# A hybrid layer on eight cores: memory, GDN and output weights used as whole float32 words, and a reordered end

## Chip, cores and metric

The kernel runs as one launch on the 8 cores of one Trainium2 chip (two dies of four cores). The metric is the device time of the slowest core in microseconds. The median of the runs of the kernel before is 408.36 us.

## What is computed

One layer for two groups of requests. The input projection h = x @ w_in gives the rows of a gated DeltaNet branch (GDN: q, k, v, two logits, output gate z), of a sliding-window attention, of a cross-attention into 256 memory tokens, and three gates of 1,024 channels. Then, in float32:

```python
S = S * exp(g_last) + k_decayed.T @ v_new                        # GDN, chunk by chunk
o_g = rms_norm(q @ S + qk @ v_new) * silu(z)
o_s = softmax(window scores, sink) @ v ; o_x = softmax(memory scores) @ mv
merged = sum(sigmoid(gate_b) * (branch_b @ w_branch[b]) for b in (g, s, x))
x = layer_norm(alpha * x + merged @ w_o)
y = layer_norm(alpha * x + square(relu(x @ w_up)) @ w_down)
```

x has 512 prompt rows and 8 streams of 16 rows. The final states, the convolution's end and the key and value caches are outputs too.

## The kernel before

Each core has 80 rows of its own: a chunk of 64 prompt rows and one stream of 16. For the GDN recurrence it also forms keys and values of a window of 512 prompt rows, its own last, and of its 16 stream rows.

**Weights** come as 144 loads of 128 x 1024 float32 (512 KB), in the order of `LOAD_ORDER`: v, q, k, z, window keys, values and queries, memory queries, memory keys and values, 24 gate loads, 12 branch loads (0 to 3 window, 4 to 7 memory, 8 to 11 GDN), 8 wo, 32 up, 32 down. SyncE (SP) issues them in that order on one queue into ring slots. A load waits until its slot's last reader is done; `slot_plan` says which. Sets of slots join the ring when other tensors in their place have died: one set at `FIRST_M` (ahead of branch 0, when the memory branch's output products are done), the last at `FIRST_LATE` (ahead of wo 7, which waits for `oi`, the GDN's within-block product).

**Split and whole loads.** Most loads are split: ScalarE (ACT) casts the high part of the words (`ring_high`, L1161, five buffers, up to `AHEAD` = 4 loads ahead), VectorE (DVE) subtracts it for the low part (`ring_low`, L1426, up to `LOW_AHEAD` = 3 ahead; GpSimd (POOL) does it for a few early ones), and TensorE (PE) makes three products (high by high, low by high, high by low) for each half of 512 columns (`product`, L475). The activations are split the same way, by `high_part` on ACT (L1349) and `low_part` on DVE (L1439). A load named in `WHOLE` (window keys, values and queries, memory queries) goes to PE straight from the ring as float32 (L488): no cast, no low part, only the wait for its arrival.

**Order of the work.** Each engine has its own program, written in the order in which it runs. `token_job` is a generator: one step is one load's products into a bank of PSUM, so that loads can be put between other work with `next`. In the stretch before the change's main place, the inversion of the blocks' triangular matrices (stages ut, y1, dt, du, y2, dv, uu, wt) is mixed with gate loads by `gate_steps`. Then follows the chain of eight state blocks (L861 on): PE's `ws` product (L868), DVE's new values, PE's state product `ds` (L884), DVE's `new_state`, each needing the one before. Between these PE takes two steps at a time of `side_work` by `aside`: the attentions' turned probabilities and output products (ow, ows, om, oms), the rest of the gate loads, the window branch loads.

I call what follows the chain the tail. On PE: the last state products (L884, and L889 for the stream), `oi`, memory branch loads, the turn of the normalised GDN rows (`ogt`, L916), GDN branch loads, the turns of the merged rows (`mtr`, L904), the wo loads, warm-up matmuls on a constant tile `still` (`keep_warm`, L524), the turns of the normalised x (`xtr`), then the MLP. `keep_warm` computes nothing that is used; its counts are `WARM_HEAD` and `WARM_EACH` at the start, `WARM_OG` ahead of `ogt`, `WARM_LN` behind wo. DVE multiplies branch results by gates into `merged` (`branch_out`, L1672, L1674), makes the layer norm (L1721 to L1737) and, in program order between these, low words: `result(stage, i, more)` first makes the low words up to `more` loads beyond the one that the stage needs (`ahead`), then waits for the stage.

## Time and profile before

| | us |
|---|---|
| three runs | 410.31, 407.97, 408.36 (median 408.36) |
| profiled execution | 410.49 |
| its span, core 3, the slowest | 408.6 |
| spans of cores 0 to 7 | 402.7, 404.2, 404.4, 408.6, 404.0, 401.2, 403.9, 404.7 |

The span goes from the first to the last instruction of the core. Busy times of an engine can overlap those of others; a matmul of two float32 operands has two records each in the trace. A granted clock of 1.00 stands for 2.4 GHz, 0.50 for 1.2 GHz, and a window's clock is a mean. The chain of waits lists, from the last instruction backwards, what each piece of work waited for.

### The profile page before, as it was taken

To read this page: it belongs to the slowest core of one execution; us is meant where nothing else is said; L and a number is where in the kernel's file an instruction comes from. 1 tells how busy PE (TensorE), PEld (TensorE's weight loads), DVE (VectorE), ACT (ScalarE), POOL (GpSimd) and SP (SyncE) were. 2 spreads that over 40 slices of the span, in tenths; PEclk is the share of its full clock that TensorE was granted. 3 is DMA by queue.
4 is the path that set the end of the run, shared out by engine and by line. 5 is a ranking of instruction groups with operands and counts; after the bars stand their busy time and mean duration, and the time that the engine had idled before them with its cause. 6 is when DMAs were issued, how large, how long until landed. Compare 5 with 4: busy or idle time off the path is not lost.

```text
span 408.6 us, 5883 instructions; the slowest of 8 cores (401.2 to 408.6 us)
## 1 busy us (share of the span) xinstructions
PE 381.0 (93%) x2235; PEld 286.0 (70%) x2235; DVE 292.5 (72%) x403; ACT 223.6 (55%) x368; POOL 58.2 (14%) x76
## 2 busy tenths in 40 slices
PE   6999799999999999999989999997798999999992
PEld 4898698786854987779878666665465666666661
DVE  2669968426466994283735878689886999998974
ACT  3554530359823933916442765545445888887750
POOL 2444743030352054000000000000000000000000
PEclk9799899999999889999969999999898999999998
DMA  7983821008727658553150699988583999999931
GB/s 205 345 228 141 247 70 45 2 4 245 267 69 219 208 150 241 200 174 115 53 201 8 207 300 322 288 300 283 197 269 131 296 321 319 351 348 323 340 146 32
DMA packets 26553, 83.85 MB, mean 205 GB/s; under 512 B 5491, under 2 KB 5731, under 8 KB 26397
## 3 DMA queue, kind: packets, MB, share of 16 engines
q1 hardware_dynamic: 24749, 79.38, 59.9%
q0 software_dynamic: 1776, 4.09, 3.9%
q8 instruction: 18, 0.29, 0.3%
q14 instruction: 10, 0.08, 0.1%
HBM read 82.03 MB, written 1.55 MB: 205 GB/s over the span
## 4 chain that ended last, share of the span: by engine, by line
PE 67%; DVE 15%; DMA 6%; ACT 4%; issue 4%; SPq 3%; DVEq 0%
PE psum L475 46%; PE psum L607 8%; DMA ring<-w_all 4%; DVE ring_low L1426 3%; DVE conv_acc L1454 2%; PE psum L884 2%; PE psum L868 2%; DVE sub_terms L1556 2%; PE psum L649 1%; PE psum L488 1%; DMA sub_n<-diag_n 1%; DVE sub_t L1557 1%; SPq L1020 1%; DVE conv_acc L1452 1%; SPq L993 1%
## 5 line engine op out<-in xcount | busy, mean ns | idle before, releaser
L1161 ACT CAST ring_high<-ring 128x1024 fp32r<-128x1024 f32 x131 | 135.6, 1053 | 60.3 <-PE psum L475 40.2
L1426 DVE TENSOR_TENSOR ring_low<-ring,ring_high 128x1024 fp32r<-128x1024 f32 x121 | 144.7, 1236 | 12.8 <-ACT ring_high L1161 11.6
L475 PE MATMUL psum<-x_parts_high,ring_high 128*128 128x264 f32 x112 | 32.8, 292 | 3.3 <-DVE ring_low L1426 2.9
L475 PE MATMUL psum<-x_parts_high,ring_low 128*128 128x264 f32 x112 | 32.5, 290 | 0.0
L475 PE MATMUL psum<-x_parts_low,ring_high 128*128 128x264 f32 x112 | 32.4, 290 | 0.0
L1058 POOL TENSOR_TENSOR ring_low<-ring,ring_high 128x1024 fp32r<-128x1024 f32 x10 | 25.5, 2551 | 31.6 <-ACT ring_high L1161 31.5
L475 PE MATMUL psum<-ring_high,x_T_high 128*80 128x512 f32 x64 | 26.0, 407 | 0.4 <-DVE x_T_low L1439 0.4
L475 PE MATMUL psum<-ring_low,x_T_high 128*80 128x512 f32 x64 | 25.8, 403 | 0.0
L475 PE MATMUL psum<-ring_high,x_T_low 128*80 128x512 f32 x64 | 25.7, 402 | 0.0
L475 PE MATMUL psum<-ring_high,hidden_T_high 128*80 128x512 f32 x64 | 25.2, 394 | 0.0
L475 PE MATMUL psum<-ring_low,hidden_T_high 128*80 128x512 f32 x64 | 25.1, 392 | 0.0
L475 PE MATMUL psum<-ring_high,hidden_T_low 128*80 128x512 f32 x64 | 25.1, 392 | 0.0
L475 PEld LDWEIGHTS psum<-x_parts_high,ring_high 128*128 128x128 f32 x112 | 21.8, 195 | 3.8 <-DVE ring_low L1426 3.4
L475 PEld LDWEIGHTS psum<-x_parts_low,ring_high 128*128 128x128 f32 x112 | 21.8, 195 | 0.0
L475 PEld LDWEIGHTS psum<-x_parts_high,ring_low 128*128 128x128 f32 x112 | 21.7, 194 | 0.0
L475 PE MATMUL psum<-ring_high,x_own_high 128*80 128x512 f32 x48 | 19.9, 414 | 0.0
L475 PE MATMUL psum<-ring_high,x_own_low 128*80 128x512 f32 x48 | 18.9, 394 | 0.0
L475 PE MATMUL psum<-ring_low,x_own_high 128*80 128x512 f32 x48 | 18.9, 393 | 0.0
L1452 DVE TENSOR_SCALAR conv_acc<-kv_padded,conv_taps 128x531 f32<-128x531 f32 x8 | 5.5, 689 | 15.6 <-ACT kv_padded L1178 15.4
L1176 ACT COPY kv_padded<-psum 128x264 f32<-128x264 f32 x8 | 3.0, 376 | 24.8 <-PE psum L475 24.8
L1454 DVE SCALAR_TENSOR_TENSOR conv_acc<-kv_padded,conv_taps,conv_acc 128x531 f32<-128x531 f32 x16 | 14.4, 898 | 0.6
L524 PE MATMUL psum<-still 128*128 128x256 f32 x42 | 13.5, 464 | 0.9 <-DVE still L1406 0.9
(410 smaller groups left out, 816.2 us busy)
## 6 DMA issues: line engine op xcount, KB each, us to landing
ring<-w_all SPq DMA_DIRECT2D x141, 512.0 KB, 8.9
ln_rows<-ln SPq DMA_DIRECT2D x4, 320.0 KB, 9.2
x_window<-xT SPq DMA_DIRECT2D x4, 264.0 KB, 8.3
x_window<-xT SPq DMA_DIRECT2D x2, 528.0 KB, 8.8
mem_T<-memT POOLq DMA_DIRECT2D x1, 1024.0 KB, 10.5
ring<-w_all SPq DMA_DIRECT2D x2, 256.0 KB, 6.2
cst<-consts POOLq DMA_DIRECT2D x1, 512.0 KB, 8.2
cache_mem_k_T<-cmkT POOLq DMA_DIRECT2D x1, 512.0 KB, 6.4
```

Of the source, the lines that this page charges most:

```text
L475: mm = pe.matmul(out, stands[x], moves[w], start=start and n == 0, stop=stop and n == 2)
L488: mm = pe.matmul(ps[b][0:rows, :], lhsT(k), w[:, c], start=k == 0, stop=k == ksteps - 1)
L524: pe.matmul(ps[bank][:, 0:256], still.to_broadcast([P, P]), still.to_broadcast([P, 256]), start=True, stop=True)
L607: mm = pe.matmul(b[0:rows, h, 0:cols], lhsT(h), rhs(h), start=True, stop=True)
L868: mm = pe.matmul(b[rows, h, :], WT[:, t, h, rows], S[:, h, :], start=True, stop=True)
L884: mm = pe.matmul(b[:, h, :], KD[rows, t, h, :], UV[rows, t, h, :], start=True, stop=True)
L1058: pool.tensor_tensor(ring_low[slot], ring[slot], ring_high[high % HIGHS], ALU.subtract).then_inc(sem("w_low_pool"), 1)
L1161: act.copy(ring_high[m % HIGHS], ring[PLAN[n][0]]).then_inc(sem("w_high"), 1)
L1426: dve.tensor_tensor(ring_low[slot], ring[slot], ring_high[m % HIGHS], ALU.subtract).then_inc(sem("w_low"), 1)
L1452: then_wait(dve.tensor_scalar(dst, src[:, 0:n], tap[:, 0:1], None, ALU.mult))
L1454: then_wait(dve.scalar_tensor_tensor(dst, src[:, w:w + n], tap[:, w:w + 1], dst, ALU.mult, ALU.add))
L1556: then_wait(dve.tensor_tensor(terms, row, subT[0:SUBP, :, 0:i, 0:i], ALU.mult))
```

## The change

The memory and GDN branch loads and all of wo become whole; their activations (`o_mem_T`, `o_gdn_T`, `merged_T`) are then one float32 tile each, written by one ACT copy, with no low part. The slots of `FIRST_M` join at branch 3. Gate loads are spread otherwise: two fewer between dt and du, two between the last uu and wt products, and one behind each item of `side_work`, with fixed banks. The last two state products move behind wo on PE, their state updates behind the low parts of x on DVE. ACT does the stream's memory softmax ahead of gate 1, and the sigmoid of the first gates ahead of the window attention's copies. Some lookaheads of low words become shorter, and the counts of warm-up matmuls change.

```diff
-WARM_HEAD, WARM_EACH, WARM_OG, WARM_LN = 5, 1, 3, 8
+WARM_HEAD, WARM_EACH, WARM_OG, WARM_LN = 12, (6, 2, 2, 2, 2), 0, 6
...
-SPLIT = [n for n, (name, i) in enumerate(LOAD_ORDER) if name not in WHOLE]
+WHOLE_BRANCHES = 4
+def is_whole(name, i):
+    return name in WHOLE or name == "wo" or (name == "branch" and i >= WHOLE_BRANCHES)
+SPLIT = [n for n, (name, i) in enumerate(LOAD_ORDER) if not is_whole(name, i)]
...
-    LOAD_AT["mk", 1], LOAD_AT["gate", 4], LOAD_AT["gate", 16], LOAD_AT["branch", 0], LOAD_AT["wo", 7])
+    LOAD_AT["mk", 1], LOAD_AT["gate", 4], LOAD_AT["gate", 16], LOAD_AT["branch", 3], LOAD_AT["wo", 7])
...
-                whole_words = name in WHOLE
+                whole_words = is_whole(name, load0)
...
-                    yield from token_job("gate", "gate", j, own, load0=4 * j)
+                    yield from token_job("gate", "gate", j, own, load0=4 * j, banks=(7,) if j in (2, 3) else None)
...
-                if t < 4:
+                if t in (0, 2):
                     gate_steps(1)
...
+                if t in (2, 3):
+                    gate_steps(1)
             def side_work():
...
-                b1, b2 = claim("pt1", pool="m"), claim("pt2", pool="m")
+                b1, b2 = claim("pt1", banks=(5,)), claim("pt2", banks=(6,))
...
                 yield
+                next(gates)
+                yield
...
+            def state_change(n, t, rows):
+                b = heads(claim("ds", n))
+                for h in range(H):
+                    mm = pe.matmul(b[:, h, :], KD[rows, t, h, :], UV[rows, t, h, :], start=True, stop=True)
+                last_of("ds", mm, n)
...
-                b = heads(claim("ds", n))
...
+                if not last:
+                    state_change(n, t, rows)
+                else:
                     pe.wait_ge(*said_by("qkt_out"))
                     per_head("oi", 0, lambda h: qkdT[0:OWN, h, :], lambda h: UV[0:OWN, t, h, :], OWN, P)
...
-                whole(token_job("branch", "branch", 2 + half, lambda k: both(oXT, k), ksteps=4, load0=4 + 2 * half, pool="g"))
+                whole(token_job("branch", "branch", 2 + half, lambda k: oXT[:, k, :], ksteps=4, load0=4 + 2 * half, pool="g"))
...
-                job = token_job("branch", "branch", 4 + half, lambda k: both(oGT, k), ksteps=4, load0=8 + 2 * half, pool="g")
+                job = token_job("branch", "branch", 4 + half, lambda k: oGT[:, k, :], ksteps=4, load0=8 + 2 * half, pool="g")
...
-                return token_job("wo", "wo", half, lambda k: both(mT, k), load0=4 * half, pool="g")
+                return token_job("wo", "wo", half, lambda k: mT[:, k, :], load0=4 * half, pool="g")
...
             whole(out_job(1))
+            state_change(NBLK - 1, LAST, slice(0, CHUNK))
+            state_change(NBLK, LAST, slice(CHUNK, OWN))
...
-            for stage in ("ow", "ows", "om", "oms"):
-                high_part(stage)
...
+            gate_out(2)
+            first = g4[0:OWN, 0:RAW_GATES, :]
+            act.activation(first, first, ACT.Sigmoid).then_inc(sem("sigmoid_out"), 1)
+            high_part("ow")
+            high_part("ows")
+            out("om", act.copy(oXT[:, :, 0:CHUNK], by(result("om")[:, 0:H * CHUNK], H)))
+            out("oms", act.copy(oXT[:, :, CHUNK:], by(result("oms")[:, 0:H * ST], H)))
...
-            high_words(ahead("oi", 0, AHEAD))
+            high_words(ahead("oi", 0, LOW_AHEAD))
...
-            high_part("ogt")
+            out("ogt", act.copy(oGT, by(result("ogt", 0, 0)[:, 0:H * OWN], H)))
...
-            high_part("mtr", 0)
-            high_part("mtr", 1)
+            for i in range(2):
+                out("mtr", act.copy(mT[:, 4 * i:4 * i + 4, :], by(result("mtr", i)[:, 0:4 * OWN], 4)))
...
+            low_words(ahead("wt", 2, LOW_AHEAD))
...
-                result("ws", n - 1)
+                result("ws", n - 1, 2)
...
-                result("ds", n)
+                result("ds", n, 2)
...
-                r = result("branch", i, LOW_AHEAD if n < 2 else 1)[rows, :]
+                r = result("branch", i, LOW_AHEAD if n == 0 else 1)[rows, :]
...
-            low_part("ogt")
...
-            low_part("mtr", 0)
...
             low_part("xtr", 1)
+            new_state(NBLK - 1)
+            new_state(NBLK)
```

The order of instructions, built from the two programs, shows three places (its line numbers are those of each file; a number behind a name tells buffers apart). First DVE in the tail, behind the GDN rows' norm. `merged_term` and `merged` are a branch result times its gate, added up. Before:

```order
L1701 RECIPROCAL o_meansq_174<-o_meansq_174 80x4
L1703 TENSOR_TENSOR o_rows_171<-o_tmp_172,o_meansq_174 80x512
L1426 TENSOR_TENSOR ring_low13_228<-ring13_206,ring_high0_237 128x1024
L1426 TENSOR_TENSOR ring_low14_229<-ring14_207,ring_high1_238 128x1024
L1426 TENSOR_TENSOR ring_low15_230<-ring15_208,ring_high2_239 128x1024
L1426 TENSOR_TENSOR ring_low16_231<-ring16_209,ring_high3_240 128x1024
L1439 TENSOR_TENSOR o_gdn_T_low_164<-psum,o_gdn_T_high_163 128x320
L1672 TENSOR_TENSOR merged_term_176<-psum,gates_last_170 80x512
L1674 TENSOR_TENSOR merged_175<-merged_175,merged_term_176 80x512
L1672 TENSOR_TENSOR merged_term_176<-psum,gates_last_170 80x512
L1674 TENSOR_TENSOR merged_175<-merged_175,merged_term_176 80x512
```

After:

```order
L1732 RECIPROCAL o_meansq_172<-o_meansq_172 80x4
L1734 TENSOR_TENSOR o_rows_169<-o_tmp_170,o_meansq_172 80x512
L1456 TENSOR_TENSOR ring_low21_233<-ring21_211,ring_high2_236 128x1024
L1703 TENSOR_TENSOR merged_term_174<-psum,gates_last_168 80x512
L1705 TENSOR_TENSOR merged_173<-merged_173,merged_term_174 80x512
L1703 TENSOR_TENSOR merged_term_174<-psum,gates_last_168 80x512
L1705 TENSOR_TENSOR merged_173<-merged_173,merged_term_174 80x512
L1703 TENSOR_TENSOR merged_term_174<-psum,gates_first_167 80x512
L1705 TENSOR_TENSOR merged_173<-merged_173,merged_term_174 80x512
L1703 TENSOR_TENSOR merged_term_174<-psum,gates_first_167 80x512
L1705 TENSOR_TENSOR merged_173<-merged_173,merged_term_174 80x512
L1456 TENSOR_TENSOR ring_low18_230<-ring18_208,ring_high3_237 128x1024
```

Four low words and the low part of the turned GDN rows stood ahead of the merged terms of the memory branch; now it is one low word, that of up 0 (`ring_low21`), and those of later up loads follow behind all four pairs.

Next, PE from the end of wo to the first up product (`x1_T`). Before:

```order
L475 MATMUL psum<-ring_high2_239,merged_T_low_178 80x512
L475 MATMUL psum<-ring_high2_239,merged_T_high_177 80x512
L475 MATMUL psum<-ring_low20_235,merged_T_high_177 80x512
L475 MATMUL psum<-ring_high2_239,merged_T_low_178 80x512
L524 MATMUL psum<-still_49 128x256 x8
L904 MATMUL psum<-cst_50,x1_179 128x80 x8
L475 MATMUL psum<-ring_high3_240,x1_T_high_180 80x512
L475 MATMUL psum<-ring_low21_236,x1_T_high_180 80x512
L475 MATMUL psum<-ring_high3_240,x1_T_low_181 80x512
```

After:

```order
L496 MATMUL psum<-ring17_207,merged_T_175 80x512 x2
L496 MATMUL psum<-ring20_210,merged_T_175 80x512 x2
L892 MATMUL psum<-u_rows_100,k_rest_91 128x128 x8
L532 MATMUL psum<-still_49 128x256 x6
L932 MATMUL psum<-cst_50,x1_176 128x80 x8
L483 MATMUL psum<-ring_high2_236,x1_T_high_177 80x512
L483 MATMUL psum<-ring_low21_233,x1_T_high_177 80x512
L483 MATMUL psum<-ring_high2_236,x1_T_low_178 80x512
```

The last wo products are two whole ones for each load; the last two state products (L892) stand behind them and ahead of the warm-up.

Last, PE at the start of the chain of blocks, where side items (turned window and memory probabilities) lie between the first state product and the first product with the state. Before:

```order
L787 MATMUL psum<-cst_50,window_scores_142 64x128
L884 MATMUL psum<-u_rows_100,k_rest_91 128x128 x4
L792 MATMUL psum<-cst_50,window_scores_s_143 128x128
L794 MATMUL psum<-cst_50,window_scores_s_143 80x128
L800 MATMUL psum<-cst_50,mem_probs_144 128x128 x4
L868 MATMUL psum<-state_140,w_T_98 64x128 x4
L806 MATMUL psum<-cst_50,mem_probs_s_145 128x128 x2
```

After:

```order
L797 MATMUL psum<-cst_50,window_scores_142 64x128
L892 MATMUL psum<-u_rows_100,k_rest_91 128x128 x4
L483 MATMUL psum<-ring_high2_236,x_own_high_104 80x512
L483 MATMUL psum<-ring_low10_222,x_own_high_104 80x512
L483 MATMUL psum<-ring_high2_236,x_own_low_105 80x512
L483 MATMUL psum<-ring_high2_236,x_own_high_104 80x512
L483 MATMUL psum<-ring_low10_222,x_own_high_104 80x512
L483 MATMUL psum<-ring_high2_236,x_own_low_105 80x512
L804 MATMUL psum<-cst_50,window_scores_s_143 128x128
L806 MATMUL psum<-cst_50,window_scores_s_143 80x128
L902 MATMUL psum<-state_140,w_T_98 64x128 x4
L483 MATMUL psum<-ring_high3_237,x_own_high_104 80x512
```

A gate load's six products stand behind each side item, where before the next item followed.

## Rows read from the trace of the kernel before

**Rows 1.** The page: the span, and PE's granted clock in forty slices (tenths).
```profile
span 408.6 us, 5883 instructions; the slowest of 8 cores (401.2 to 408.6 us)
...
PEclk9799899999999889999969999999898999999998
```

**Rows 2.** Busy us by stage on core 3: PE, PEld, DVE, ACT, POOL, clock, DMA share, GB/s.
```profile
275.00:290.00 15.00, 11.88 (x56) 7.47 (x55) 13.96 (x18) 8.06 (x10) 0.00 (x0) 1.00 0.78 275
290.00:309.00 19.00, 15.38 (x67) 10.37 (x66) 15.72 (x20) 8.01 (x12) 0.00 (x0) 0.91 0.68 220
```

**Rows 3.** Chain of waits, core 3: start us, us, what.
```profile
264.38 0.34 PE psum L878 x2
...
277.82 0.43 ACT o_gdn_T_high L1349
...
281.98 0.70 DVE merged_term L1672
...
291.01 1.06 ACT ring_high L1161
...
298.67 4.63 DVE ring_low L1426 x4
303.30 0.60 DVE x L1721
...
307.22 0.51 PE psum L904 x4
...
308.82 12.85 PE psum L475 x48
...
321.95 5.53 PE psum L475 x24
```

**Rows 4.** What PE waited for, core 3, 264 to 310 us: total, times, longest.
```profile
PE psum L475 <- DVE merged_T_low L1439: 3.0, 2, 2.0
PE psum L475 <- DVE ring_low L1426: 1.7, 2, 1.0
PE psum L904 <- DVE x L1737: 1.3, 2, 1.0
```

**Rows 5.** Chain of waits, core 5.
```profile
260.15 0.34 PE psum L878 x2
...
303.04 11.27 PE psum L475 x48
```

**Rows 6.** PE busy (instructions), granted clock, DMA share, GB/s, core 3.
```profile
206.00:262.00 56.00, 54.91 (x310) 0.94 0.69 217
262.00:302.00 40.00, 33.93 (x158) 0.96 0.78 270
302.00:316.00 14.00, 12.35 (x53) 0.88 0.52 170
```

**Rows 7.** Timeline of PE, core 3, query projections: start us, us, line, operation.
```profile
125.52 7.03 PE L488 MATMUL psum<-ring,x_own_kept 128*80 128x512 f32 x16
132.38 0.44 PE L514 MATMUL psum<-cst,qs_tokens 80*128 80x80 f32 x4
```

**Rows 8.** Timeline of PE in the tail, core 3.
```profile
266.17 1.16 PE L884 MATMUL psum<-u_rows,k_rest 64*128 64x128 f32 x8
...
268.34 1.10 PE L607 MATMUL psum<-u_rows,qk_decayed_T 80*80 80x128 f32 x8
...
302.57 3.64 PE L524 MATMUL psum<-still 128*128 128x256 f32 x16
```

**Rows 9.** What PE waited for, core 5, chain of blocks.
```profile
PE psum L868 <- DVEq L1660: 1.1, 1, 1.1
```

**Rows 10.** DMA issues: queue, count, KB each, median us from issue to landing.
```profile
ring<-w_all SPq DMA_DIRECT2D x141, 512.0 KB, 8.9
```

**Rows 11.** PE busy and granted clock in one-microsecond windows, core 3.
```profile
145.00:146.00 1.00, 1.00 (x12) 0.81 0.28 84
293.00:294.00 1.00, 1.00 (x4) 0.50 0.62 254
```

More of the change, by code:

```diff
@@ L316, in build @@
         zs = new("z_silu", 512)
-        oGT, oST, oXT = ([by(a, H) for a in parts(n, H * OWN)] for n in ("o_gdn_T", "o_window_T", "o_mem_T"))
+        oGT, oXT = (by(new(n, H * OWN), H) for n in ("o_gdn_T", "o_mem_T"))
+        oST = [by(a, H) for a in parts("o_window_T", H * OWN)]
         g4, g2 = by(new("gates_first", 4 * 512, R_KV), 4), by(new("gates_last", 2 * 512, R_N), 2)
@@ L323, in build @@
         merged, mtmp = new("merged", DM, R_VB), new("merged_term", 512, R_VB + 2 * DM)
-        mT = [by(a, KT) for a in parts("merged_T", KT * OWN, R_KB, R_KV + 2560)]
+        mT = by(new("merged_T", KT * OWN, R_KB), KT)
         x1 = new("x1", DM, R_KB + 1536)
@@ L370, in TURNED @@
             src = ps[BANK[stage, i]]
[L371 to L375 removed]
+            if stage == "ow":
+                return by(src[:, 0:H * CHUNK], H), [a[:, :, 0:CHUNK] for a in oST]
+            if stage == "ows":
+                return by(src[:, 0:H * ST], H), [a[:, :, CHUNK:] for a in oST]
+            dst = {"xtr": x1T, "htr": hT}[stage]
             return by(src[:, 0:4 * OWN], 4), [a[:, 4 * i:4 * i + 4, :] for a in dst]
@@ L795, in side_work @@
                 yield
+                next(gates)
+                yield
                 pe.wait_ge(*said_by("m_prob"))
-                b = claim("mpt", pool="m")
+                b = claim("mpt", banks=(6,))
                 for st in range(2):
@@ L802, in side_work @@
                 yield
+                next(gates)
+                yield
                 pe.wait_ge(*said_by("ms_prob"))
-                b = claim("mst", pool="m")
+                b = claim("mst", banks=(5,))
                 for st in range(2):
@@ L808, in side_work @@
                 yield
+                next(gates)
+                yield
                 pe.wait_ge(*said_by("probs_zero"))
@@ L820, in side_work @@
                 yield
+                next(gates)
+                yield
                 pe.wait_ge(*said_by("pts_out"))
-                b = claim("ows", pool="m")
+                b = claim("ows", banks=(5,))
                 for g in range(2):
@@ L828, in side_work @@
                 yield
+                next(gates)
+                yield
                 pe.wait_ge(*said_by("mpt_out"))
-                b = claim("om", pool="m")
+                b = claim("om", banks=(6,))
                 for h in range(H):
@@ L836, in side_work @@
                 yield
+                next(gates)
+                yield
                 pe.wait_ge(*said_by("mst_out"))
-                b = claim("oms", pool="m")
+                b = claim("oms", banks=(5,))
                 for h in range(H):
@@ L843, in side_work @@
                 last_of("oms", mm)
+                yield
+                next(gates)
                 yield
@@ L881, in _ @@
                     pe.wait_ge(sem("ws_out"), n)
-                b = heads(claim("ds", n))
-                for h in range(H):
-                    mm = pe.matmul(b[:, h, :], KD[rows, t, h, :], UV[rows, t, h, :], start=True, stop=True)
-                last_of("ds", mm, n)
-                if last:
-                    b = heads(claim("ds", n + 1))
-                    for h in range(H):
-                        mm = pe.matmul(b[:, h, :], KD[CHUNK:OWN, t, h, :], UV[CHUNK:OWN, t, h, :], start=True, stop=True)
-                    last_of("ds", mm, n + 1)
+                if not last:
+                    state_change(n, t, rows)
+                else:
                     pe.wait_ge(*said_by("qkt_out"))
@@ L1359, in _ @@
             out("mst", act.copy(mspT_flat, result("mst")[:, 0:NMEM]))
-            for stage in ("ow", "ows", "om", "oms"):
-                high_part(stage)
-            act.wait_ge(sem("conv_kept"), 2)
-            for j in range(RAW_GATES, GATES):
+            gate_out(2)
[5 more added lines that the diff above has]
+            out("oms", act.copy(oXT[:, :, CHUNK:], by(result("oms")[:, 0:H * ST], H)))
+            for j in range(3, GATES):
                 gate_out(j)
-                if j == RAW_GATES:
-                    act.wait_ge(sem("gate_out"), RAW_GATES)
-                    first = g4[0:OWN, 0:RAW_GATES, :]
-                    act.activation(first, first, ACT.Sigmoid).then_inc(sem("sigmoid_out"), 1)
             act.activation(unused, eps_n, ACT.Sqrt)
-            high_words(ahead("oi", 0, AHEAD))
+            high_words(ahead("oi", 0, LOW_AHEAD))
             act.wait_ge(*said_by("oi_out"))
@@ L1686, in _ @@
                     new_state(i)
-                elif stage in ("ow", "ows", "om", "oms"):
+                elif stage in ("ow", "ows"):
                     low_part(stage)
```

24 lines of the change are left out of this document (9 added, 15 removed).

## The prediction, made blind

> **What bounds the kernel now.** I read the page's span and clock line first [rows 1]: the slowest core needs 408.6 us of the profiled execution's 410.49, so 1.9 us lie around the span; the granted clock of TensorE (PE) is 0.9 or more in most of the forty slices. That says only that a gain must come from stretches where PE idles, does less, or runs at the lower clock. The table by stage shows one such stretch next to the change [rows 2]: of the 15.00 us from 275 to 290 PE is busy 11.88, of the 19.00 from 290 to 309 it is busy 15.38 at a mean clock of 0.91, while VectorE (DVE) is busy 13.96 and 15.72. From 309 on (the MLP) and in the chain of state blocks PE has no gaps, and neither loses a matmul by the change.
>
> So I followed the chain of waits through that stretch, which I call the tail: from the end of the last stream query product E (264.38 + 0.34 = 264.72 on core 3) to the first product of the up projection P (308.82): 44.1 us [rows 3]. DVE's low words (1.16 us each) and ScalarE's (ACT) casts (1.06) stand in that chain between PE's products, and near its end four low words of 4.63 us are done before the second half of x enters the layer norm. The list of PE's waits in the tail names the same [rows 4]: 3.0 for the low part of the turned merged rows, 1.7 for low words, 1.3 for the normalised x. The whole tail on core 5, which has no stretch of low clock there, is 303.04 - (260.15 + 0.34) = 42.55 us [rows 5]. The difference to core 3's 44.1 is its clock: the first 48 up products take 12.85 us on core 3 and 11.27 on core 5, and the windows say 0.96 and 0.88 for core 3 [rows 3, 5, 6]: 1.6 to 1.7 us a stretch (40 x 0.04; 14 x 0.12). In the second after 293 the granted clock is 0.50, the level of 1.2 GHz, right behind the longest wait of PE [rows 11]. Of the sixteen such windows (these two on each of eight cores) eleven are below 1.00.
>
> **The change part by part.**
>
> *Whole words, on PE.* Sixteen loads (8 of the branches, 8 of wo) go from three products per half to one full-precision product. A split load costs 5.53 / 4 = 1.38 us [rows 3]; sixteen matmul records of the query projections, which go whole already, take 132.38 - 125.52 = 6.86 us for four loads, 1.715 each [rows 7]. So PE gets 16 x 0.33 = +5.3 us of work. ACT loses 16 casts of 1.06 and DVE 16 low words of 1.16. That saves time only where they were waited for.
>
> The rule against this edit comes from the Trainium skill, "FP8 and Floating Point Precision", section "TensorE Precision Notes": true FP32 takes four passes through the array. As an estimate from that page, four passes against three would be 1.38 x 4/3 = 1.84 us a load, 0.13 above the row, 2.0 us more over sixteen; by it the forecast would be 406.0. The row is of the same operation and decides the sum.
>
> *The tail after, counted from E.* The last window branch load ends at 1.45 (the state product that stands behind it now starts at 266.17 [rows 8]); the two state products that stood next (268.34 - 266.17 = 2.17 us) have moved behind wo, so the within-block product follows, 1.10 long: 2.55. Four whole memory loads, 4 x 1.715: 9.4. By then the gated norm of the GDN rows is ready, as before (its DVE and ACT steps lie beside PE). Turn 0.51, one ACT copy 0.43, 0.1 between them: 10.4. Two GDN loads: 13.8; the first of branch 5: 15.6. There PE must turn the merged rows. On DVE the merged terms of branches 2 to 4 stand behind the low word of load up 0 (the order shows it), which waits for ACT's cast, and that stands behind the copy of 10.4: cast to 11.5, low word to 12.6 (1.06 and 1.16), three pairs of 0.70 + 0.70: 16.8. PE idles 1.3 us there, where it idled about as long before. Turn 17.3, second load of branch 5 19.0, two wo loads 22.4, second turn with its copy 1.0 (here PE waits out the copy): 23.4, six wo loads 33.7. The layer norm's chain from there is 307.22 - 303.30 = 3.9 us [rows 3]; the two state products (2.17) and six warm-up matmuls (3.64 / 8 = 0.455 each [rows 8], 2.7) take PE 4.9, so PE is 1.0 later than the norm: 38.6. Turn, high and low part of x to the first up product, 308.82 - 307.22 = 1.6: **40.2**. Against core 5's 42.55 that is **-2.3**. Said another way: about 7 us of PE's waits become some 3.5 (1.3 at the merged rows, three turns of 0.5 to 1.0) and 5.3 us of products come in; the rest is the four low words that no longer hold up the layer norm.
>
> *Clock in the tail.* The wait of 2.0 us ahead of the second turned half, and the one at the end of the norm, were what low stretches followed. The first is gone, the last is filled with PE work; the 1.3 us at the merged rows stays. I take one low stretch of the slowest core as gone: **-1.6** (0 to -3.3, both ends kept).
>
> *The chain of blocks (207 to 265).* The same 16 gate and 4 branch loads and side items are only mixed in another order, and PE is busy throughout but for about a microsecond (54.91 of 56 [rows 6]), so the length of PE's own work is unchanged. On cores that keep full clock PE waits 1.1 us once for DVE's new values [rows 9]; a gate load between side items can cover that. With 0 to -1.1 I take **-0.5**. Could the mixing cost? A gate load ahead of a state product delays that product by up to 1.38 us, but what it runs was due in the same stretch; the sum of a busy engine stays.
>
> *Nothing, by cover.* The warm-ups at the head (5 to 12, 1 to 6) fill PE before x's low parts are there, and the first convolution is held by loads and ACT: 0, within 0.5 either way. Gate loads moved among the inversion steps are the same products in the same stretch: 0, within 0.5. Freed slots that join at branch 3, not branch 0: three loads have one set less to go to, but PE has no wait for an arrival in the chain; 0, at worst one load of 1.4 us late. The two state updates of 0.7 each that DVE makes during the up products: DVE is behind PE's pace there by no more than that, and PE holds several hidden parts; 0. ACT's new order moves copies of gates behind those of the attention: the gates' readers are merged terms that run later, ACT has idle time in that stretch, and casts of whole loads leave it more: 0.
>
> Sum: -2.3 - 1.6 - 0.5 = **-4.4**. The profiled execution's 410.49 would become 406.1. It lies 2.1 above the median shown, 408.36; taken off the median the forecast is **404.0 us**.
>
> **Rivals.**
>
> B, the clock stays as it is: the 1.3 us gap at the merged rows and the turns around it leave the low stretches where they were. For: a gap of about 1 us stands before low stretches now. Against: the tail's longest wait (2.0 us) goes. 404.0 + 1.6 = 405.6.
>
> C, the chain's low stretch goes too. Core 3's window from 206 to 262 has a clock of 0.94 (56 x 0.06 = 3.4 us lost) [rows 6]; the new order could bring work to PE where it idles about 1 us before. For: four of eight cores run this stretch at 1.00. Against: that idle time lies before the chain and the change leaves most of it. 404.0 - 3.0 = 401.0.
>
> D, up 0 comes late. Its load is queued on SP behind wo 7, whose slot comes free about E + 2.9; with the median 8.9 us from issue to landing [rows 10] it is there at E + 11.8, not the 10.4 that the sum uses, and DVE's merged terms stand behind its low word. +1.4, and 1.6 for a low stretch behind the longer gap: 407.0. Against: at the tail's end the queues are less loaded than in the median.
>
> E, slower: the full-precision products draw the whole die into the lower granted clock of 0.81 that rows show in the memory projections [rows 11]. Over the tail's whole loads, 16 x 1.715 = 27.4 us, each takes 1/0.81 = 1.235 times as long: +6.4 us, so 410.4, slower than before. It decides from 4.4 / 0.235 = 19 us of whole loads in that state; fewer leave a gain. Against: the query loads that go whole now ran from 125.52 on at 1.715 us, which is no reduced clock [rows 7]. The Trainium skill, "TensorE: Matmul & The Clock Gate", Part 1, tells of such a state: 13/16 of the clock once three cores of a die run dense matmuls; 13/16 is the 0.81 of the row, and no row of the tail shows it.
>
> **How the numbers follow.** Forecast 0.50; B 0.20; C 0.12; D 0.08; E 0.06; other 0.04. The range goes from just under C (401.0 less 0.6 for the head and inversion steps) to just over D (407.0 plus 1.0, the load that is late by FIRST_M in part): 400.4 to 408.0; E and the rest are left out. One per cent is what a measurement of this kernel can tell from no change: 404.28 and 412.44. The forecast lies 0.3 below the first, so a little over half of its 0.50 counts as faster (0.28), with all of C (0.12), a fifth of B (0.04) and 0.02 of the rest: 0.46. Slower by over 1% needs E on top of the old low stretches and something more: 0.04. Within 1%: 0.50.
>
> **What would show it.** Right: P - E near 40 on a core at full clock; no `ring_low` of a wo load on DVE and a PE wait of 1 to 1.5 us for the merged rows, just ahead of the first turn, with DVE parked at the low word of up 0; whole loads of 1.7 us in the tail at clock 1.00; the layer norm's chain starting at the end of wo's last product; fewer than eleven low stretches between E and the up products over the eight cores. Wrong: a tail of over 42 us on a core at full clock; whole loads of 2.1 us (E); up 0's cast waiting for its load (D); PE waiting in the chain for a bank or for gate words; PE gaps among the up products, where today there are none.

## The result, and the profile after

The changed kernel takes 403.94 us (median) for 408.3 of the kernel before in the same set of runs; the ratio is 0.9886, with a 95% interval of 0.9841 to 0.9931. The profiled execution is 402.97 us, its slowest core 4. Runs that were disturbed on one die are left out of the ratios; the changed kernel has one, of 420.11 us, which is still in the median of its eight runs, and the median of the other seven is 402.97 us.

The page of the changed kernel, span and granted clock in forty slices:

```profile
span 401.1 us, 5804 instructions; the slowest of 8 cores (393.7 to 401.1 us)
...
PEclk9999899999999999999999999999999999999998
```

Of the seven slices below 9 between the two ends in [rows 1], one is left. The windows of PE (busy time, count, clock, DMA share, GB/s) on core 4 say the same for chain, tail and the start of the MLP, where core 3 had 0.94, 0.96 and 0.88 [rows 6]:

```profile
206.00:262.00 56.00, 55.06 (x333) 1.00 0.82 249
262.00:302.00 40.00, 36.74 (x126) 1.00 0.86 281
302.00:316.00 14.00, 13.17 (x62) 1.00 0.67 204
```

On all eight cores these windows are now at 1.00. The chain of waits on core 4 through the tail (start us, us, what); E is 261.61 + 0.32 = 261.93:

```profile
261.61 0.32 PE psum L912 x2
...
264.38 0.33 SPq L1047
264.75 8.19 DMA ring<-w_all
272.96 1.05 ACT ring_high L1191
...
275.18 0.69 DVE merged_term L1703
...
279.62 0.47 PE psum L932 x4
280.09 5.15 PE psum L496 x12
...
286.03 10.53 PE psum L496 x24
296.56 2.17 PE psum L892 x16
298.73 2.81 PE psum L532 x12
...
302.92 11.27 PE psum L483 x48
```

P - E is 302.92 - 261.93 = 41.0 us, for 44.1 on core 3 and 42.55 on core 5 [rows 3, 5]. The low words and casts of wo that stood in the chain before [rows 3] are gone. In their place stands one load: SP issues it 2.4 us after E, it needs 8.19 us to land, ACT casts it at E + 11.0, and only when its low word is made do DVE's merged terms begin. PE waits for them (total, times, longest), on core 4 and then on core 0:

```profile
PE psum L932 <- DVE merged L1705: 2.2, 1, 2.2
```

```profile
PE psum L932 <- DVE merged L1705: 1.1, 1, 1.1
```

On core 5 the same load is there in time (E = 259.76 + 0.32 = 260.08):

```profile
259.76 0.32 PE psum L912 x2
...
270.00 1.06 ACT ring_high L1191
...
299.97 11.28 PE psum L483 x48
```

Its cast starts at E + 9.9, right behind the copy of the turned GDN rows, and P - E is 39.9. Cores 0 and 3 have 39.9 too; the other five have 40.1 to 41.0.

The move of the time between the two slowest cores (core 3 before, core 4 after), from the timelines of PE, adds up to their profiled executions' 7.5 us:

| stretch | before, core 3 | after, core 4 | difference |
|---|---|---|---|
| start to the first turned window probabilities | 207.4 | 208.0 | +0.6 |
| from there to E (the chain) | 57.3 | 53.9 | -3.4 |
| E to P (the tail) | 44.1 | 41.0 | -3.1 |
| P to the end | 99.8 | 98.2 | -1.6 |

### The profile page after: what moved, and what is told of

Same layout as the page of the kernel before. It is cut to its first block, busy times and chain, and to the rows that moved or that the text cites. A ratio compares the mean times of both kernels' runs of the same rounds, so it can differ in the third digit from the quotient of the medians.

```text
span 401.1 us, 5804 instructions; the slowest of 8 cores (393.7 to 401.1 us)
## 1 busy us (share of the span) xinstructions
PE 380.3 (95%) x2225; PEld 278.9 (70%) x2225; DVE 272.3 (68%) x382; ACT 207.1 (52%) x352; POOL 58.1 (14%) x76
## 4 chain that ended last, share of the span: by engine, by line
PE 70%; DVE 11%; DMA 7%; ACT 4%; issue 4%; SPq 3%; DVEq 0%
PE psum L483 44%; PE psum L615 9%; DMA ring<-w_all 6%; PE psum L496 6%; DVE conv_acc L1484 2%; PE psum L892 2%; PE psum L902 2%; DVE sub_terms L1586 2%; PE psum L657 1%; DVE ring_low L1456 1%; SPq L1050 1%; DVE sub_t L1587 1%; DMA sub_n<-diag_n 1%; DVE conv_acc L1482 1%; SPq L1023 1%
## 5 line engine op out<-in xcount | busy, mean ns | idle before, releaser
L1191 ACT CAST ring_high<-ring 128x1024 fp32r<-128x1024 f32 x115 | 119.6, 1054 | 52.4 <-DMA ring<-w_all 27.4
L1456 DVE TENSOR_TENSOR ring_low<-ring,ring_high 128x1024 fp32r<-128x1024 f32 x105 | 126.0, 1238 | 13.3 <-ACT ring_high L1191 11.7
L532 PE MATMUL psum<-still 128*128 128x256 f32 x64 | 17.8, 430 | 0.9 <-DVE still L1436 0.9
L496 PE MATMUL psum<-ring,x_own_kept 128*80 128x512 f32 x32 | 15.8, 645 | 0.0
```

Source lines behind the costliest of these rows:

```text
L496: mm = pe.matmul(ps[b][0:rows, :], lhsT(k), w[:, c], start=k == 0, stop=k == ksteps - 1)
L532: pe.matmul(ps[bank][:, 0:256], still.to_broadcast([P, P]), still.to_broadcast([P, 256]), start=True, stop=True)
L1191: act.copy(ring_high[m % HIGHS], ring[PLAN[n][0]]).then_inc(sem("w_high"), 1)
L1456: dve.tensor_tensor(ring_low[slot], ring[slot], ring_high[m % HIGHS], ALU.subtract).then_inc(sem("w_low"), 1)
```

## The experiments

There are twelve. Ratios are to the kernel before, with 95% intervals; the other columns are worked out from the traces. "Low" counts the cores, of eight, with a stretch of granted clock 0.50 (the tail's count runs on into the first up products).

| kernel | ratio | chain, us | low | tail P - E, us | low |
|---|---|---|---|---|---|
| before | | 55.3 to 58.6 | 4 | 42.6 to 44.1 | 7 |
| changed | 0.989 (0.984 to 0.993) | 53.9 to 54.0 | 0 | 39.9 to 41.0 | 0 |
| 1 before, whole words alone | 1.009 (1.005 to 1.013) | 55.3 to 57.3 | 5 | 45.1 to 48.5 | 7 |
| 2 changed, old warm-ups | 0.986 (0.981 to 0.991) | 53.9 to 54.0 | 0 | 42.1 to 43.3 | 0 |
| 3 changed, up 0's low word behind | 0.980 (0.976 to 0.984) | 53.9 | 0 | 38.7 | 0 |
| 4 changed, state products back | 0.986 (0.982 to 0.990) | 53.9 to 54.0 | 0 | 41.6 | 3 |
| 5 changed, gate loads back | 0.999 (0.996 to 1.002) | 54.4 to 57.3 | 4 | 40.5 to 45.2 | 4 |
| 6 changed, gate steps back | 0.993 (0.991 to 0.996) | 53.9 to 57.1 | 4 | 39.9 to 40.3 | 0 |
| 7 changed, wo split | 0.979 (0.974 to 0.983) | 53.9 | 0 | 36.8 to 39.3 | 0 |
| 8 as 3, four warm-ups behind wo | 0.980 (0.976 to 0.984) | 53.9 | 0 | 38.0 to 40.9 | 0 |
| 9 changed, none of the sixteen loads whole | 0.993 (0.990 to 0.996) | 53.9 | 0 | 41.9 to 43.8 | 7 |
| 10 as 9, four warm-ups behind wo | 0.993 (0.990 to 0.996) | 53.9 | 0 | 42.9 to 44.4 | 8 |
| 11 before, gate steps alone | 1.022 (1.016 to 1.028) | 59.1 to 66.8 | 8 | 42.5 to 44.1 | 5 |
| 12 as 7, nothing parked, four warm-ups | 0.972 (0.967 to 0.976) | 53.9 | 0 | 36.5 | 0 |

**1. Whole words alone, in the old order.**

```diff
-SPLIT = [n for n, (name, i) in enumerate(LOAD_ORDER) if name not in WHOLE]
+SPLIT = [n for n, (name, i) in enumerate(LOAD_ORDER) if not is_whole(name, i)]
...
-            high_part("ogt")
+            out("ogt", act.copy(oGT, by(result("ogt", 0, 0)[:, 0:H * OWN], H)))
```

(and the same for the turned memory and merged rows)

> The kernel before with whole words for the memory, GDN and wo loads (one float32 tile and one copy for their activations), everything else in the old order with the old warm-ups and lookaheads. Theory (whole words pay only together with the moved state products and the shorter lookaheads): the sixteen loads add 5.3 us to PE, the low words that go were mostly beside PE, and DVE now stands at low words of up 0 to 2 ahead of the memory terms, so the stretch from the end of the last stream query product (E) to the first up product (P) is 43 to 44 us on a core at full clock, where it was 42.6; low clock stays in the chain and in the tail; ratio to before 0.995 to 1.01. Rival (the whole words are the gain): P - E of 41 or less at full clock, ratio 0.99 or less.

Slower than before. The ratio lies in the range that was expected, but the tail is longer than the 43 to 44 us: 45.1 to 48.5. PE's waits in the tail of core 0, and the chain of waits there:

```profile
PE psum L912 <- DVE merged L1684: 4.2, 1, 4.2
```

```profile
268.11 8.41 DMA ring<-w_all
276.54 1.05 ACT ring_high L1169
...
278.76 0.69 DVE merged_term L1682
...
283.19 0.77 PE psum L912 x4
```

The lookahead of low words is counted in split loads. With sixteen loads whole, "three ahead" of the memory terms reaches to up 0 and beyond, over loads that must land first; DVE stands at that low word, PE waits 4.2 us for the merged rows (3.4 on the other seven cores), and low clock follows on core 0 (281 to 288 at 0.51):

```profile
281.00:288.00 7.00, 4.81 (x10) 0.51 0.29 104
```

**2. The old warm-ups.**

```diff
-WARM_HEAD, WARM_EACH, WARM_OG, WARM_LN = 12, (6, 2, 2, 2, 2), 0, 6
+WARM_HEAD, WARM_EACH, WARM_OG, WARM_LN = 5, (1, 1, 1, 1, 1), 3, 8
```

> The changed kernel with the old warm-up counts (5 and 1 at the head, 3 ahead of the GDN turn, 8 behind wo). Theory (the clock in the chain is held by the gate loads that moved, the head is set by transfers): only the tail changes, by 1.3 us ahead of the GDN turn and 0.9 behind wo, so P - E is 2 us longer, the chain from the first turned window probabilities to E stays at 53.9 us at full clock, and the time is 1.5 to 2.5 us longer than the changed kernel's. The head's low clock from 10 to 17 us comes back and costs nothing. Rival (the warm-ups at the head keep the clock up later): chain of 55 us or more on several cores, low clock again at 201 to 213 us, time 4 us or more longer.

The tail is longer by the 2.2 us that were worked out (42.1 for 39.9 where up 0 is in time), the chain's clock doesn't move:

```profile
8.00:16.00 8.00, 6.32 (x24) 0.57 0.98 296
206.00:262.00 56.00, 56.00 (x326) 1.00 0.80 258
```

The head's low clock is back on seven of eight cores (8 to 16 us here), and the first product on the convolved keys comes at a median of 94.0 us, as before (93.9) and as with the new warm-ups (93.5 to 95.5 over the kernels of this study). The time doesn't show the 2.2 us: the ratio's interval overlaps the changed kernel's nearly whole. The spread of the stretch before the chain from core to core (201 to 208 us to its start) is larger than the effect, so the tail's lengths tell the two apart, not the ratios.

**3. The low word of up 0 behind the merged terms.**

```diff
-                r = result("branch", i, LOW_AHEAD if n == 0 else 1)[rows, :]
+                r = result("branch", i, LOW_AHEAD if n == 0 else 0)[rows, :]
```

> The changed kernel with no lookahead of low words in the merged terms of the memory and GDN branches, so that the low word of up 0 stands behind them on DVE. Theory (the late arrival and cast of up 0 hold the merged terms and so the first turn): PE's wait ahead of the first turn of merged rows, 1.3 to 2.4 us in the changed kernel, goes; P - E falls from 39.9 to 41.0 to about 38.5 us on every core; time 1.3 to 2.0 us less. Rival (something else is late there, such as the gates' sigmoid or DVE's terms themselves): P - E falls by less than 0.5 us. Second rival: the first up products then wait for their low words, and the gain comes back there.

As expected, to 0.2 us, in the tail: 38.7 on every core, no wait for merged rows left, none for low words at the up products. PE's waits in the tail of core 6, the slowest:

```profile
PE psum L483 <- DVE x_T_low L1469: 0.8, 1, 0.8
PE psum L496 <- ACT o_gdn_T L1409: 0.5, 1, 0.5
PE psum L496 <- ACT merged_T L1416: 0.5, 1, 0.5
```

The ratio fell by 0.009, about 3.5 us, where the tail gives 1.2 to 2.3. The rest isn't explained; in these traces the slowest core begins its chain at 205.8 us here and at 208.0 in the changed kernel.

**4. The state products back ahead of the within-block product.**

```diff
                 else:
+                    state_change(n, t, rows)
+                    state_change(n + 1, t, slice(CHUNK, OWN))
                     pe.wait_ge(*said_by("qkt_out"))
...
             whole(out_job(1))
-            state_change(NBLK - 1, LAST, slice(0, CHUNK))
-            state_change(NBLK, LAST, slice(CHUNK, OWN))
```

(and `WARM_LN` 8 for 6, and the two state updates back on DVE)

> The changed kernel with the last two state products back ahead of the within-block product on PE, their state updates back there on DVE, and eight warm-ups behind wo for six. Theory: 2.2 us more ahead of the memory loads, 0.7 to 1.1 less behind wo: P - E of 41.2 to 42 us where up 0 is in time; time 1 to 1.7 us longer than the changed kernel's. Rival (the move is worth nothing, since PE only waits for that time further down): P - E within 0.4 us of the changed kernel's.

41.6 on every core: the move, with two warm-ups fewer, is worth 1.7 us of tail where up 0 is in time. The time doesn't show it: the ratio is 0.986, where 1 to 1.7 us more than the changed kernel's had been expected. Behind wo PE now waits 0.9 us for x, which it did not with the state products there, and three cores have low clock again at the start of the up products, as core 4 at 299 to 303:

```profile
299.00:303.00 4.00, 4.00 (x12) 0.57 0.41 134
```

**5 and 6. The gate loads.** All of their new places undone (side items with their banks, inversion steps, ACT's order, DVE's low words between the normalised probabilities), shown in part:

```diff
-                yield
-                next(gates)
                 yield
...
-                if t in (0, 2):
+                if t < 4:
                     gate_steps(1)
...
-                if t in (2, 3):
-                    gate_steps(1)
```

> The changed kernel with the gate loads where they were (four among the dt and du products, none among the last uu and wt, none between the side items, ACT's copies and the stream's memory softmax in the old order); whole words, moved state products and new warm-ups stay. Theory (the moved gate loads shorten the chain and hold its clock): from the first turned window probabilities to E it takes 55.3 us at full clock for 53.9, and on about half of the cores 57 to 58 with low clock from about 201 to 210 us again; the tail stays at 39.9 to 41.0; time 2 to 4 us longer than the changed kernel's. Rival (the chain was relieved by ACT and DVE work that went with the whole words): chain at 53.9 us at clock 1.00 on every core, time as the changed kernel's.

and only the last two hunks of these:

> The changed kernel with only the placing of gate loads among the inversion steps undone: four among dt and du, none among the last uu and wt products. The loads between the side items stay. Theory (the two gate loads among the last inversion products keep PE at work ahead of the chain, and with that its clock): low clock at about 200 to 210 us comes back on two to five cores, costing these 2 to 3.4 us, while cores without it keep 53.9 us. Rival (the order inside the chain does it): clock 1.00 through the chain on every core, 53.9 us on all.

Both give the low clock back to four of eight cores in the chain, so the gate loads among the last inversion products are needed for it. On core 0 of the second kernel:

```profile
202.00:209.00 7.00, 6.72 (x24) 0.53 0.89 239
209.00:262.00 53.00, 53.00 (x316) 1.00 0.78 239
```

Where the clock stays, the first takes 54.4 us through the chain and the second 53.9. So of the 1.4 us that the chain lost at full clock against the kernel before, 0.4 belong to what the first undoes beside the inversion steps: the loads between side items, with ACT's order and the low words that go with them. The other 0.9 is there without a gate load between side items. It goes with PE's wait of 1.1 us for the first new state [rows 9], which is gone in the first kernel too. The chain of waits on core 5 before shows what held that state up, a low word on DVE:

```profile
207.41 1.08 DVE ring_low L1426
208.49 0.61 DVE state L1652
```

On core 5 of the first kernel DVE's timeline has that low word behind the state:

```profile
206.60 0.69 DVE L1666 COPY state<-psum 128x512 f32<-128x512 f32 x1
...
209.86 1.22 DVE L1440 TENSOR_TENSOR ring_low<-ring,ring_high 128x1024 fp32r<-128x1024 f32 x1
```

5 and 6 both have the change's shorter lookahead there (`result("ds", n, 2)`, two loads ahead for three), which is the likely reason; no run has it alone. In the changed kernel one low word does stand ahead of the state again (207.97 on core 5), and PE runs a gate load's products meanwhile and doesn't wait.

The first kernel is as slow as the one before, since its tail, expected at 39.9 to 41.0, goes up to 45.2: on core 0 up 0 needs 9.64 us to land, PE waits 3.7 us for the merged rows, and low clock follows on four cores. Why the load is later there isn't shown.

**11. The gate steps alone, on the kernel before.** The hunk of 6 the other way round, in the old order.

> The kernel before with only the gate loads among the inversion steps moved: two for four among dt and du, two among the last uu and wt products. Theory (that alone keeps the clock in the chain): clock 1.00 from about 200 to 215 us on all cores or all but one, from the first turned window probabilities to E 55.3 us on these cores where four of eight took 57.3 to 58.6; the tail stays at 42.6 to 44.1 with its low clock; time 1 to 3 us below the kernel before, ratio 0.992 to 0.998. Rival (it takes the interleaving in the chain, or the whole words, too): low clock stays at about 201 to 212 us on three cores or more, ratio 0.998 or above.

The theory fell in this form: slower by 2.2%. The chain of waits on core 0, and its windows:

```profile
204.44 3.34 DVE ring_low L1428 x3
207.78 0.61 DVE state L1654
208.49 1.97 PE psum L870 x8
```

```profile
205.00:208.00 3.00, 0.18 (x2) 1.00 1.01 399
208.00:212.00 4.00, 3.51 (x17) 0.57 0.02 7
```

With the gate loads at the end of the inversion steps, DVE makes three low words (3.34 us) at the old lookahead ahead of the first new state; PE waits 3.3 us for it on all eight cores, and behind that wait the clock is low on all eight. On four of them it stays at 0.50 for 20.5 us, and their chain takes 66.6 to 66.8 us. In the changed kernel one of these low words is made earlier, between the normalised probabilities (`low_words(ahead("wt", 2, LOW_AHEAD))`), the shorter lookahead leaves one for later, and the one that is left is covered by the gate load between side items. 6 shows that these alone don't keep the clock either, so the steps need their companions and these need the steps. Which of the companions matters most no run shows.

**7. wo split, the branches whole.**

```diff
-    return name in WHOLE or name == "wo" or (name == "branch" and i >= WHOLE_BRANCHES)
+    return name in WHOLE or (name == "branch" and i >= WHOLE_BRANCHES)
...
-                r = result("branch", i, LOW_AHEAD if n == 0 else 1)[rows, :]
+                r = result("branch", i, LOW_AHEAD if n < 2 else 1)[rows, :]
```

(and the high and low parts of the turned merged rows back)

> The changed kernel with wo split again: eight casts on ACT, eight low words on DVE, merged rows turned into a high and a low part, three products a half, and the longer lookahead of low words in the memory terms; the branch loads stay whole. Theory (whole words pay for wo because low words and low parts stand in the tail's chain): PE's products get 2.7 us less, but waits for the low parts of the turned rows (about 1 us each) and low words ahead of the layer norm come back: P - E of 39.5 to 42 us, not better than the changed kernel's 39.9 to 41.0; low clock in the tail or at the up products on some cores. Rival (whole words on wo are a loss that other parts of the change pay for): P - E of 38.5 us or less and a time 1.5 us or more below the changed kernel's.

The rival is right: five cores have 36.8 us, and the time is lower (ratio 0.979). Against 3, which also has no wait for up 0, whole words on wo cost 38.7 - 36.8 = 1.9 us; eight loads at 0.33 are 2.7, less what the low parts of the merged rows take. The other three cores have 38.0 to 39.3, and the chain of core 7 shows why:

```profile
257.96 1.06 ACT ring_high L1191
...
260.19 0.68 DVE merged L1701
260.86 0.61 DVE u_rows L1671
261.51 1.10 PE psum L615 x8
```

DVE stood at a low word of wo ahead of the merged terms of the window branch and the last new values; the within-block product waited 2.1 us for these:

```profile
PE psum L615 <- DVE u_rows L1671: 2.1, 1, 2.1
```

**8. Four warm-ups behind wo, with 3.**

```diff
-WARM_HEAD, WARM_EACH, WARM_OG, WARM_LN = 12, (6, 2, 2, 2, 2), 0, 6
+WARM_HEAD, WARM_EACH, WARM_OG, WARM_LN = 12, (6, 2, 2, 2, 2), 0, 4
```

> The changed kernel with the low word of up 0 behind the merged terms and four warm-ups behind wo for six. Theory: behind wo PE is busy 4.8 us while x needs about 4.0, so two warm-ups fewer give 0.7 to 0.9 us; P - E falls from the 38.7 us that the first of the two edits gave to 37.8 to 38.0 on every core, at clock 1.00 in the up products; time about 1 us below that version. Rival (the norm itself takes that long): P - E stays at 38.7 and PE waits for x by as much as the warm-ups gave. Second rival: PE's wait draws low clock at the start of the up products, 1.6 us on some cores.

38.0 on six cores, 0.65 less, at clock 1.00; the ratio, 0.980 as in 3, doesn't show the 1 us that was expected of the time. Core 2 has 40.9: there ACT stood at the cast of an up load ahead of its copy of the second turned half.

```profile
279.49 1.05 ACT ring_high L1191
280.54 0.34 ACT merged_T L1416
280.92 3.66 PE psum L496 x8
```

**9 and 10. None of the sixteen loads whole, in the new order.**

```diff
-    return name in WHOLE or name == "wo" or (name == "branch" and i >= WHOLE_BRANCHES)
+    return name in WHOLE
```

(and the high and low parts of all their activations back, with the longer lookahead of 7; 10 has four warm-ups behind wo as well)

> The changed kernel with none of its sixteen loads whole: the memory, GDN and wo loads are split as before, with high and low parts of their activations and the old lookaheads of low words in the memory terms; the moved gate loads, the moved state products and the new warm-ups stay. Theory now (after the split wo gained: whole words cost PE 0.33 us a load and what they save is beside PE; the gain is the new order): PE has 5.3 us less of products than the changed kernel, pays about 0.5 for the low part of the turned GDN rows and up to 1.2 for each turned half of the merged rows, so P - E is 34 to 36 us on most cores, time 3 to 5 us below the changed kernel's. Rival (whole words pay for the memory and GDN loads, whose activations come late): P - E of 36.8 us or more, not better than the version with only wo split.

> As the version with none of the sixteen loads whole, with four warm-ups behind wo for six. Theory: 0.7 us less in P - E than that version, as it was with whole words (38.69 to 38.05), clock 1.00 at the start of the up products. Rival: four low words stand ahead of the second half of the norm again, PE then waits for x, and P - E falls by less than 0.3.

The rival of 9 is right: 41.9 to 43.8 us, for the 34 to 36 that were expected. PE's waits in the tail of core 4 of 9:

```profile
PE psum L483 <- DVE ring_low L1456: 3.5, 2, 2.8
PE psum L483 <- DVE merged_T_low L1469: 3.0, 2, 2.0
PE psum L483 <- DVE o_gdn_T_low L1469: 1.9, 1, 1.9
PE psum L483 <- DVE x_T_low L1469: 0.6, 1, 0.6
```

These are 9.0 us of waits. In 7, which differs by whole words for the memory and GDN loads, such waits are 2.5 us on the same core. So the split of these eight loads saves 2.7 us of products and costs 6.5 us of waits, with low clock at 270 to 273 on this core. For the memory and GDN loads whole words pay, though not for what PE does in them: what their low words and low parts would hold up comes late and stands in a row. Fewer warm-ups gain nothing here: 10 has 42.9 to 44.4 us, where 0.7 less than 9 had been expected.

**12. The parts together.** 7 with four warm-ups, and no low word of wo, nor its cast, ahead of the GDN rows' norm:

```diff
+            cap = [sum(n <= LOAD_AT["branch", 3] for n in SPLIT)]
             def low_words(count):
-                while taken[0] < min(count, len(SPLIT)):
+                while taken[0] < min(count, cap[0]):
...
             dve.tensor_tensor(o, o_tmp[rows, :, :], spread(o_ms[rows, :], P), ALU.mult).then_inc(says("og_out"), 1)
+            cap[0] = len(SPLIT)
```

> The version with only wo split, with four warm-ups behind wo for six, and with no low word of a wo load ahead of the GDN rows' norm on DVE, nor its casts ahead of the norm's squares on ACT. Theory (where that version took 38.0 to 39.4 us from E to P, on three of eight cores, DVE stood at the low word of a wo load that had not come, ahead of the last new values): P - E of 36.1 to 36.4 us on every core, at clock 1.00 from the chain to the up products; time at or below that version's, ratio to before 0.972 to 0.979. Rival (the low words then come too late for the merged rows): PE waits for merged rows or for wo's low words, P - E of 37 us or more on most cores. Second rival: the four warm-ups leave x late or the clock low, and P - E stays at 36.8.

The fastest of the study, ratio 0.972: 36.5 us on every core, for 36.1 to 36.4 expected. The three late cores of 7 are gone; of the warm-ups' 0.7 us only 0.3 came, because four low words again end just ahead of the second half of x:

```profile
287.84 4.63 DVE ring_low L1457 x4
292.47 0.60 DVE x L1752
...
296.38 0.51 PE psum L932 x4
```

## Why the prediction came out as it did

The median of 403.94 us lies within 0.1 us of the forecast, but that close a meeting is luck. The terms gave 406.1 for the profiled execution; it came out at 402.97, and two of the three terms were too small.

*The tail, -2.3.* Right in mechanism and close in size: 42.6 to 39.9 on the cores where up 0 was in time, -2.7, and 41.0 on the slowest core, -1.6. From E the steps had been put at 10.4 (first GDN product), 16.8 (first turn of merged rows), 33.7 (end of wo) and 40.2; on core 0 they are 10.1, 16.6, 33.5 and 39.9. Most of the difference is the within-block product, taken with its full 1.10 us, of which part overlaps. The last state products behind wo (4) and DVE parked at up 0's low word (3) (numbers are those of the experiments) were the places named. Neither part of the change gives this alone: whole words in the old order take 45.1 to 48.5 us (1), the new order without them 41.9 to 43.8 (9).

*Rival D* came in half on five cores: up 0 was cast at E + 11.0 on core 4, between the 10.4 of the sum and the rival's 11.8, and cost up to 1.1 us. No low clock followed.

*The clock in the tail, -1.6.* Too small by half: I took one low stretch of the slowest core as gone, because the wait ahead of the merged rows stays. It stays (1.1 and 2.2 us above) and no low clock follows it; eleven windows below 1.00 became none. On the slowest cores both stretches went, 1.6 us in the tail (44.1 on core 3, 42.55 on core 5 at full clock) and 1.6 in the up products. The length of the wait alone doesn't decide: low clock followed one of 2.0 us before [rows 4] and follows none of 2.2 us now. Both parts bear on it: with nothing whole low clock is in the tail of seven cores again (9), with the state products back at the start of the up products of three (4).

*The chain, -0.5.* Too small, and here a rival came true beside the forecast. At full clock the chain lost 1.4 us, for at most the one wait of 1.1 that the term allowed [rows 9]. The term let a gate load between side items cover that wait; it does in the changed kernel, but the wait goes without it too, as 5 shows. And C's low stretches went on all cores, 2 to 3.3 us each on four of eight. My reason against C was that PE's idle time ahead of the chain stays. It does (0.94 us on core 4), and no low clock follows it any more. Whole words have no part in this: the chain is at 53.9 us and clock 1.00 without them too (9). 5, 6 and 11 show that the gate loads' places decide, and that the steps among the inversion products are needed but not enough.

*Why the sum was met all the same.* The profiled executions differ by 7.5 us. The one of before lies 2.2 above its median of eight runs, much as the forecast had it (2.1); the changed kernel's lies at the median of the seven runs that count. So 5.3 us remain between the medians of these, for 4.4 forecast, and the eighth run makes 4.4 of it. A sum measured on the slowest core of one execution was set against medians, and what the unprofiled runs contain no trace shows. The slowest cores of the other runs that count have mean clocks of 0.983 to 0.992, for 0.988 in the profiled one, so some of them may have one more low stretch somewhere. This stays open.

*Costed at nothing.* The head: right within what can be seen (2). The up products: PE has no gap there in the changed kernel, and P to the end fell by 1.6 us from the clock alone. The slots that join at branch 3: PE's only wait around the chain is the 0.9 us ahead of it, on every core, so none is for an arrival; no run has this part alone.

*Rival E* did not come: three whole loads took 5.15 us (1.717 each) and six 10.53 (1.755), at clock 1.00. All eight cores run these loads together, and no window of the tail shows 0.81. The Trainium skill, "TensorE: Matmul & The Clock Gate", Part 1, has a whole die at 13/16 of the clock once three of its cores run dense matmuls; the trace of the tail does not agree. The four passes that the Trainium skill, "FP8 and Floating Point Precision", section "TensorE Precision Notes", gives for true FP32 had made 1.84 us a load, as an estimate; measured are 1.72 to 1.76, so the row was the better price.

What the prediction did not ask is whether each of the sixteen loads should be whole. For wo they should not: 7 against 3 has 1.9 us less in the tail.

## What to carry to other kernels

A lookahead counted in prepared tiles reaches farther in time once some tiles no longer need preparing; an in-order engine then parks at a transfer that has not landed, ahead of work that is ready. It was the wait of the changed kernel and of the experiments 1, 7 and 8 (in 8 on ACT, at a cast), and a cap by place in the program took it away in 12. Replacing three split products by one full-precision product pays only where the preparation is waited for, so it is decided load by load, from the waits behind each, not for a whole stage.

## What was not expected of the hardware

The granted clock fell to 0.50 behind some waits of 1 us and not behind others of 2 us. Over the traces of the new order with its gate steps and interleaving (nine kernels, eight cores each) the chain shows no low stretch at all; with the steps undone it shows one on four of eight cores, 6.8 us long (202.4 to 209.2 on core 0 of 6, and alike on the others), though the wait just ahead is 0.9 us on all cores of the changed kernel and of 6. Which loads stand ahead of a place was worth 3.1 us there, with the same matmuls in all.
